# A hybrid RWKV-7 and latent-attention block on 8 cores: the latent chunk moved ahead of the last value chunk, substitution on one engine, own tokens' work reordered, state by head

## The chip, the cores and the metric

The kernel runs on eight cores of one Trainium2 chip, as one launch. Each core makes the output for 128 of the 1024 tokens. It works on a window of 1024 tokens that ends with its own 128 and is padded in front, so no core waits for another. The metric is device microseconds of the slowest core. A core has TensorE (PE), VectorE (DVE), ScalarE (ACT), GpSimd (POOL) and SyncE (SP), which here only issues DMA. Each runs its own program in the order written; they meet through semaphores.

## The reference, cut to what matters

```python
def reference(x, ...):
    u = rms_norm(h, norm_mix)
    z_rwkv, c_q, c_kv, k_rope, gate_a, gate_b = split(u @ w_in)
    z_rwkv = z_rwkv + (previous_token(z_rwkv) - z_rwkv) * mu_shift
    zr, zk, zv, zw, za, zg = split(z_rwkv)
    y_a = rwkv7_branch(...)          # 8 heads of 64: the recurrence below
    y_b = mla_branch(...)            # 8 heads: attention on latents
    h = h + (sigmoid(gate_a) * y_a + sigmoid(gate_b) * y_b) @ w_out
    h = h + square(relu(rms_norm(h, norm_ffn) @ w_ff_up)) @ w_ff_down
    return rms_norm(h, norm_final)

# the recurrence, for each token and head, state is 64x64
state = state * w_t + (state @ a_t) b_t^T + v_t k_t^T
y_t = state @ r_t

# latent attention
q = rms_norm(c_q, q_norm) @ w_uq            # 64 + 32 rotated columns a head
k, v = split(rms_norm(c_kv, kv_norm) @ w_ukv)
o = softmax(causal(q @ [k, rope(k_rope)]^T * scale)) @ v
```

## The kernel before

The recurrence is done by chunks of 64 tokens. Each chunk and head has a lower triangular 64x64 matrix L; with 16 chunks and 8 heads there are 128 of them. (I + L) is inverted in 32x32 blocks: the two diagonal blocks by substitution, one system on each of the 128 partitions, and the rest by 32x32 matmuls. The work goes in stages.

- **Projections** (to 170 us). Ten chunks of 128 columns, each for the 1024 tokens, as 48 matmuls (`project`, line 1321): 0 for the decay and rate inputs, then k and v of four groups of 128 columns in turn (1 to 8), last the 128 latent columns (`KV_CHUNK`, 9). VectorE scales and mixes a finished chunk; ScalarE evaluates sigmoids and exponentials; SP loads the next chunk's weights and GpSimd splits them in two parts. Between chunks TensorE makes the loras (`lora`), squares' sums of k (`k_sums`, line 1335) and the L products (`l_products`, line 1351). ScalarE takes an L product out of PSUM into `lst` (`evac_l`), and six DMAs (`store_l`, lines 397 and 399) put it into DRAM by system. Those of the last group are issued on ScalarE's queue.
- **Own tokens** (170 to 226 us). Five own slots hold weights for the core's 128 tokens: `cq` (slot 0), r (1 and 2, two groups of columns each), the gate g (3), the gate's second weights (4). The latent's norm (`csq`, `head_sums`, `crn`) gives `cT`; from it and `w_uk`, `w_uv` come the keys of eight heads and the values; `w_uq` gives q, which is rotated. `lp`, the triangular systems one a partition, is loaded when all products are stored.
- **Substitution** (`substitute`, lines 415 and 417). For each of 31 rows a product and a sum over all earlier columns and later rows. The diagonal block b=0 is done by VectorE: 11 rows before q's rotation, 11 before the row maxima, and 4 in each of three heads of attention. Block b=1 is done by GpSimd at the same time. The results are `xs`, and `zt`, a transposed copy.
- **Attention** (226 to 274 us). For each head the scores, their row maximum on VectorE (line 1107), exponentials on ScalarE, transposes (line 1512) and the product with the values (line 1519).
- **Inverse** (274 to 307 us). `xs` and `zt` are written to DRAM (lines 475, 476, 480) and gathered from there into `xall` and `x11g` by 128-byte pieces, 64 systems by 32 rows a transfer (lines 469, 482); the blocks l21 come from the stored L products (line 473). GpSimd zeroes half of `xall` first (line 554). Then 32x32 products (lines 1544 and 1557).
- **Scan** (307 to 423 us) over the chunks, with `growth` products (line 1636), a state product (line 1649) and products that need the masked `lak` (line 1606); between them the gates' matmuls. Then the output and the **feed-forward**.

All buffers are placed by hand. In the kernel before, `xs` lies at 158 and 182 KB of a partition and `xall` at 166 KB. The places and the order of every engine's program are written out; nothing reorders them.

Of the kernel before, what the change touches and what calls it, by code (L numbers as in the profile page):

```python
# [13 lines left out]
ALU = mybir.AluOpType  # L14
ACT = mybir.ActivationFunctionType
# [23 lines left out]
ROWS_BEFORE_Q = 11  # L39
ROWS_BEFORE_SCORES = 22  # L40
ROWS_OF_HEAD = 4
HEADS_WITH_ROWS = -((ROWS_BEFORE_SCORES - BL + 1) // ROWS_OF_HEAD)
# [32 lines left out]
KV_CHUNK = NZ - 1  # L75


def k_chunk(c):
    return 1 + 2 * c


def v_chunk(c):
    return 2 + 2 * c
# [3 lines left out]
OWN_LOADS = 5  # L87

# [22 lines left out]
def program(nc, a, out):  # L111
# [14 lines left out]
    with ctx:  # L126
# [73 lines left out]
        slots = [place(x, f"own_slot{n}", [P, 8 * KB]) for n, x in enumerate((190.125, 22, 30, 198.125, 62))]  # L200
# [5 lines left out]
        cT = place(186.125, "cT", [P, T])  # L206
        csq, crn = place(54, "csq", [P, T]), place(58, "crn", [P, T])
# [3 lines left out]
        xprod = place(162.0625, "xprod", [P, 2, 256])  # L211
# [19 lines left out]
        grow = place(46, "grow", [P, 2, RC, P])  # L231
# [97 lines left out]
        s_xd, s_xst = ([sem(f"{x}{b}") for b in range(2)] for x in ("inverse_done", "inverse_stored"))  # L329
# [10 lines left out]
        s_tr, TR = sem("transposed_once"), {"cq": 1, "kr": 2, "q": 3, "o": 5, "y": 6, "merged": 8, "h": 10}  # L340
        s_ev, EV = sem("evacuated_once"), {"cq": 1, "kr": 2, "q": 3, "g": 5, "bonus": 6, "qT": 7, "o": 9, "y": 10, "merged": 12}
        s_u = sem("up_weights_loaded")
# [59 lines left out]
        def identity(ops, chain, eng, b):  # L402

            chain(eng, ops.memset(xs[b][:], 0.0))
            chain(eng, ops.memset(xs[b][:].rearrange("p s t -> p (s t)")[:, 0:BL * BL:BL + 1], 1.0))

        def substitute(eng, ops, chain, b, rows):

            eng.wait_ge(s_lp, 16)
            for r in rows:  # L410
                cols, later_rows = r + 1, BL - 1 - r
                shape = [P, cols, later_rows]
                prod = xprod[:, b, 0:cols * later_rows].rearrange("p (s t) -> p s t", t=later_rows)
                later = xs[b][:, 0:cols, r + 1:BL]
                chain(eng, ops.tensor_tensor(prod, lp[:, b, r, r + 1:BL].unsqueeze(1).to_broadcast(shape),  # L415
                                             xs[b][:, 0:cols, r:r + 1].to_broadcast(shape), ALU.mult))
                chain(eng, ops.tensor_tensor(later, later, prod, ALU.add))

        with nc.Block() as block:

            @block.sync
            def _(sp):
# [14 lines left out]
                for w in range(2, NZ):  # L437
                    sp.wait_ge(s_pj, w - 1)
                    sp.dma_start(w_raw[w % 2][:], a["w_z"][w]).then_inc(s_w[w % 2], 16)
                    if w >= 8:  # L440
                        store_l(sp, sp, w - 8)

                def load_own(n):
                    sp.dma_start(slots[n][:], a["w_own"][n]).then_inc(s_o[n], 16)
# [3 lines left out]
                sp.wait_ge(s_pj, NZ)  # L448
                load_own(1)
                store_l(sp, sp, 2)  # L450
                for n in range(2, OWN_LOADS):
                    load_own(n)
                sp.dma_start(w_uk[:], a["w_uk"]).then_inc(s_u, 16)
                sp.dma_start(w_uq[:], a["w_uq"]).then_inc(s_u, 16)
                sp.dma_start(w_uv[:], a["w_uv"]).then_inc(s_u, 16)
# [4 lines left out]
                sp.wait_ge(s_op, OUT_G)  # L460
# [9 lines left out]

                sp.wait_ge(s_xz, 1)
                for m in range(2):
                    sp.dma_start(xall[CH * m:CH * m + BL, :, BL:CH], l21_dram[m].rearrange("s c n t -> s (c n) t")).then_inc(s_xl, 16)
                sp.wait_ge(s_xd[0], 1)
                sp.dma_start(x_dram[:, :, 0].rearrange("n m s t -> (n m) (s t)"), xs[0][:].rearrange("p s t -> p (s t)")).then_inc(s_xst[0], 16)
# [120 lines left out]
            def _(act):  # L596
# [31 lines left out]
                def part_mix(w):  # L628

                    act.wait_ge(s_ze, w + 1)  # L630
                    if w:
                        act.wait_ge(s_mix, w)
# [1329 lines left out]
```

## Time and profile before

| | |
|---|---|
| runs, us | 551.55 median of 3 (551.09 to 552.47) |
| the profiled execution's own time | 555.48 |
| its span on the slowest core (core 6) | 553.7 |
| spans of the cores | 539.2 to 553.7 |
| mean granted TensorE clock | 0.939 on core 6, 0.952 to 0.958 on the others |
| busy on core 6 | PE 490.7 (89%), DVE 321.0 (58%), ACT 286.8 (52%), POOL 116.0 (21%) |

Times count from the start of core 6's span. A busy share is a mean over stages which differ; the rows further down are therefore taken by stage. In the timelines, the brackets at the end of a row give the engine's idle time ahead of it and what ended it.

### The profile page before, as it was taken

Reading aid. Unit: us, or ns where it says so; the run is one execution under the profiler, and the core shown is the slowest. Engines: PE = TensorE matmul, PEld = TensorE weight load, DVE = VectorE, ACT = ScalarE, POOL = GpSimd, SP = SyncE. Lnnn points to the kernel's source line nnn. Section 1 sums busy time; section 2 is a strip of 40 time slices with the busy share of each in tenths; the row PEclk is TensorE's granted clock in tenths of the full one; section 3 lists DMA queues with packets and bytes.
Section 4 is the critical chain, followed back from the end, with each engine's and each line's share of the span. In section 5 each row is a group of like instructions: output and inputs, shape, how many; then the busy total and the mean of one; then the engine's idle time right before and its main releaser. Section 6 shows DMA issues by size and latency. Waiting matters only on the chain.

```text
span 553.7 us, 9488 instructions; the slowest of 8 cores (539.2 to 553.7 us)
## 1 busy us (share of the span) xinstructions
PE 490.7 (89%) x3986; PEld 362.3 (65%) x3986; DVE 321.0 (58%) x505; ACT 286.8 (52%) x401; POOL 116.0 (21%) x126
## 2 busy tenths in 40 slices
PE   0999899799998679489839899999997999999995
PEld 0557577678787534267836588888885457777773
DVE  2987748694855167975311333343455568888852
ACT  4945744767573187333311445555533647776731
POOL 1022023322302038820100332333380000000000
PEclk9999799899999879979956799999999999999998
DMA  8811020013326963005894022273207989999601
GB/s 209 254 39 38 0 75 20 21 38 67 68 77 129 296 159 57 0 0 125 188 243 170 2 77 79 78 298 161 78 3 250 346 333 304 321 336 339 277 1 39
DMA packets 39565, 77.45 MB, mean 140 GB/s; under 512 B 30593, under 2 KB 30593, under 8 KB 35169
## 3 DMA queue, kind: packets, MB, share of 16 engines
q1 hardware_dynamic: 36354, 76.44, 44.1%
q10 hardware_dynamic: 3168, 0.39, 0.5%
q8 instruction: 32, 0.52, 0.4%
q14 instruction: 11, 0.09, 0.1%
HBM read 72.24 MB, written 3.67 MB: 137 GB/s over the span
## 4 chain that ended last, share of the span: by engine, by line
PE 71%; DVE 12%; ACT 8%; issue 4%; ACTq 3%; DMA 1%; POOL 0%; SPq 0%; DVEq 0%
PE bank L1321 15%; PE bank L1839 9%; PE bank L1817 5%; PE bank L1684 4%; PE bank L1621 3%; PE bank L1822 3%; PE bank L1785 3%; PE bank L1500 2%; PE bank L1519 2%; PE bank L1649 2%; PE bank L1565 2%; ACT kT L741 2%; ACTq L399 2%; PE bank L1639 2%; PE bank L1636 2%
## 5 line engine op out<-in xcount | busy, mean ns | idle before, releaser
L1321 PE MATMUL bank<-u_hi,w_hi 128*128 128x512 f32 x160 | 66.8, 417 | 12.5 <-DVE u_lo L948 12.5
L1244 DVE TENSOR_TENSOR ff_lo<-ff,ff_hi 128x1024 fp32r<-128x1024 f32 x56 | 64.9, 1220 | 13.5 <-ACT ff_hi L874 13.5
L874 ACT ACTIVATE ff_hi<-ff 128x1024 fp32r<-128x1024 f32 x56 | 54.7, 1049 | 22.0 <-PE bank L1839 16.2
L1321 PE MATMUL bank<-u_hi,w_lo 128*128 128x512 f32 x160 | 65.0, 406 | 0.0
L1321 PE MATMUL bank<-u_lo,w_hi 128*128 128x512 f32 x160 | 64.7, 404 | 0.0
L572 POOL TENSOR_TENSOR wgate_lo<-wgate,wgate_hi 128x512 fp32r<-128x512 f32 x24 | 34.2, 1453 | 98.0 <-ACT wgate_hi L800 98.0
L1321 PEld LDWEIGHTS bank<-u_hi,w_hi 128*128 128x128 f32 x160 | 31.4, 196 | 25.8 <-issue 18.0
L1321 PEld LDWEIGHTS bank<-u_lo,w_hi 128*128 128x128 f32 x160 | 31.2, 195 | 7.5
L1321 PEld LDWEIGHTS bank<-u_hi,w_lo 128*128 128x128 f32 x160 | 31.4, 196 | 7.2 <-issue 0.2
L549 POOL CAST w_hi<-w_raw 128x1024 fp32r<-128x1024 f32 x8 | 9.8, 1222 | 106.1 <-DMA w_raw<-in_w_z 106.1
L1817 PE MATMUL bank<-ff_hi,hT_hi 128*128 128x512 f32 x64 | 25.9, 405 | 0.5 <-ACT hT_hi L900 0.5
L1178 DVE TENSOR_TENSOR grow<-bank,cst 64x256 f32<-64x256 f32 x30 | 12.7, 422 | 22.4 <-PE bank L1639 22.2
L1817 PE MATMUL bank<-ff_lo,hT_hi 128*128 128x512 f32 x64 | 25.1, 392 | 0.0
L633 ACT ACTIVATE za<-zs,omm 128x1024 f32<-128x1024 f32 x9 | 10.3, 1149 | 25.9 <-DVE zs L984 25.9
L768 ACT ACTIVATE probs<-bank,stat 128x1024 f32<-128x1024 f32 x8 | 8.9, 1115 | 28.6 <-DVE stat L1108 28.5
L1839 PE MATMUL bank<-ff_hi,fT_hi 128*128 128x512 f32 x48 | 22.6, 470 | 0.0
L415 POOL TENSOR_TENSOR xprod<-lp,xs 128x31 f32<-128x31 f32 (+15 forms) x31 | 16.6, 535 | 26.7 <-DMA lp<-l_spill 24.4
L551 POOL TENSOR_TENSOR w_lo<-w_raw,w_hi 128x1024 fp32r<-128x1024 f32 x8 | 21.9, 2738 | 0.6
L1187 DVE TENSOR_TENSOR state<-bank,lam 128x256 f32<-128x256 f32 x15 | 6.3, 419 | 22.6 <-PE bank L1649 22.6
L1415 PE MATMUL bank<-uown,own_slot 128*128 128x129 f32 (+1 forms) x96 | 13.2, 301 | 6.7 <-DMA own_slot<-in_w_own 5.9
L1839 PE MATMUL bank<-ff_hi,fT_lo 128*128 128x512 f32 x48 | 18.9, 394 | 0.0
L1839 PE MATMUL bank<-ff_lo,fT_hi 128*128 128x512 f32 x48 | 18.9, 393 | 0.0
(323 smaller groups left out, 1119.7 us busy)
## 6 DMA issues: line engine op xcount, KB each, us to landing
ff<-in_w_ff_up SPq DMA_DIRECT2D x8, 2048.0 KB, 12.7
ff<-in_w_ff_down SPq DMA_DIRECT2D x8, 2048.0 KB, 11.6
wgate<-in_w_gate SPq DMA_DIRECT2D x8, 1024.0 KB, 5.5
w_raw<-in_w_z SPq DMA_DIRECT2D x10, 512.0 KB, 3.6
own_slot<-in_w_own SPq DMA_DIRECT2D x5, 1024.0 KB, 7.7
xT<-in_xT SPq DMA_DIRECT2D x8, 512.0 KB, 11.1
wout<-in_w_out SPq DMA_DIRECT2D x2, 2048.0 KB, 14.3
wo_mla<-in_w_o_mla SPq DMA_DIRECT2D x1, 2048.0 KB, 13.8
```

Source lines behind the costliest of these rows:

```text
L415: chain(eng, ops.tensor_tensor(prod, lp[:, b, r, r + 1:BL].unsqueeze(1).to_broadcast(shape), xs[b][:, 0:cols, r:r + 1].to_broadcast(shape) ...
L551: nc.gpsimd.tensor_tensor(w_lo[w % 2][:], w_raw[w % 2][:], w_hi[w % 2][:].bitcast(F32), ALU.subtract).then_inc(s_wl, 1)
L572: nc.gpsimd.tensor_tensor(wgate_lo[n % GATE_SLOTS][:, k, :], wgate[n % GATE_SLOTS][:, k, :], wgate_hi[k][:].bitcast(F32), ALU.subtract).th ...
L874: nc.scalar.activation(ff_hi[n % FF_HIS][:, piece], ff[n % FF_SLOTS][:, piece], ACT.Copy).then_inc(s_wh, 1)
L1244: nc.vector.tensor_tensor(ff_lo[n % FF_SLOTS][:, piece], ff[n % FF_SLOTS][:, piece], ff_hi[n % FF_HIS][:, piece].bitcast(F32), ALU.subtrac ...
L1321: ins = mm(ps[2 * b + g], st[b][:, k, :], mv[:, k, t], start=(k == 0 and m == 0), stop=(k == KD - 1 and m == 2))
L1621: ins = mm(ps[e // 4][other(m), e % 4 * P:(e % 4 + 1) * P], xall[own(m), system(e // 2, e % 2, i), :], wsb[own(m), i % 2, e].rearrange("p ...
L1684: ins = mm(ps[4], st, w, start=(half == 0 and k == 0 and m == 0), stop=(half == 1 and k == G_PIECES - 1 and m == 2))
L1785: ins = mm(ps[5 + g], mT[:, k, :], wout[j][:, k % 4, g * HALF:(g + 1) * HALF], start=(k == 0), stop=(k == KD - 1))
L1817: mm(ps[3 + nb % 2], hT_hi[:, k, :], w[:, k, :], start=(k == 0 and m == 0), stop=False)
L1822: ins = mm(ps[3 + nb % 2], hT_lo[:, k, :], w_h[:, k, :], start=False, stop=(k == KD - 1))
L1839: ins = mm(ps[5 + g], st[:, nb % 2, k, :], w[:, k, columns_], start=(nb == 0 and at == 0 and m == 0), stop=(nb == NB - 1 and at == FB // P ...
```

## The change

**Chunks.** The latent columns become chunk 8 and the last v group chunk 9. `project` takes a table of pieces that TensorE does in the midst of a chunk. The L product of group 1 and the squares of group 2 go to step 5 of group 2's k chunk; the L product of group 2 and the squares of group 3 to steps 7 and 13 of the latent chunk; the latent's sums and the last L product to steps 7 and 12 of the last v chunk.

**Loads.** All stores of L products are on SP. `lp` comes ahead of `w_uk`, own slot 2, `w_uq`, 3, `w_uv` and 4, in this order, and each of the three weights gets a semaphore of its own. Slots 3 and 4 are loaded only as far as they are used.

**Substitution.** Both blocks are in one instruction on VectorE, over `xs` with a dimension for the block: rows 0 to 9 ahead of r's second half, 10 to 15 ahead of g, 16 and 17 ahead of the rotation, 18 to 21 ahead of the row maxima, and 3 in each of the heads 0 to 2. `xs` lies now at 170 KB, under `xall`, so that zeroing `xall` and the two l21 gathers wait until `xs` and `zt` are stored.

**Own tokens.** r's second half, g and the values are placed among the keys.

**State by head.** The state product is made by head, on 64x64 quadrants; `grow` keeps just these.

```diff
-ROWS_BEFORE_Q = 11
-ROWS_BEFORE_SCORES = 22
-ROWS_OF_HEAD = 4
+ROWS_BEFORE_R, ROWS_BEFORE_G, ROWS_BEFORE_Q, ROWS_BEFORE_SCORES, ROWS_OF_HEAD = 10, 16, 18, 22, 3
...
-KV_CHUNK = NZ - 1
+KV_CHUNK = NZ - 2
+K_AT, V_AT = (1, 3, 5, 7), (2, 4, 6, 9)
...
-        xs = [place(x, f"xs{b}", [P, BL, BL]) for b, x in enumerate((158, 182.125))]
+        xs = place(170.0625, "xs", [P, 2, BL, BL])
...
-        grow = place(46, "grow", [P, 2, RC, P])
+        grow = place(46, "grow", [P, 2, RC, RH])
...
-        def substitute(eng, ops, chain, b, rows):
+        def substitute(rows):
             for r in rows:
                 cols, later_rows = r + 1, BL - 1 - r
-                shape = [P, cols, later_rows]
+                shape = [P, 2, cols, later_rows]
...
+                dch(nc.vector, nc.vector.tensor_tensor(prod, lp[:, :, r, r + 1:BL].unsqueeze(2).to_broadcast(shape),
+                                                       xs[:, :, 0:cols, r:r + 1].to_broadcast(shape), ALU.mult))
+                dch(nc.vector, nc.vector.tensor_tensor(later, later, prod, ALU.add))
...
                 sp.wait_ge(s_pj, NZ - 1)
                 load_own(0)
-                sp.wait_ge(s_pj, NZ)
+                sp.wait_ge(s_ab, RC)
                 load_own(1)
-                store_l(sp, sp, 2)
+                store_l(sp, sp, 3)
...
+                sp.wait_ge(s_xd, 1)
...
+                sp.wait_ge(s_xst, 48)
                 sp.wait_ge(s_xz, 1)
...
-                identity(nc.gpsimd, pch, pool, 1)
-                substitute(pool, nc.gpsimd, pch, 1, range(BL - 1))
-                nc.gpsimd.memset(stat[:, 60:61], 0.0).then_inc(s_xd[1], 1)
+                pool.wait_ge(s_kvp, NH + NT)
+                pool.wait_ge(s_xst, 48)
+                nc.gpsimd.memset(xall[:, :, 0:BL], 0.0).then_inc(s_xz, 1)
...
-                evac_l(RC - 1)
-                store_l(act, nc.scalar, RC - 1)
...
-                for c in range(1, RC):
-                    project(k_chunk(c), *((lambda: k_sums(0), KD) if c == 1 else ()))
-                    pe.wait_ge(s_rc, c)
-                    lora(c, 0, 4, s_prw)
-                    if c >= 2:
-                        pe.wait_ge(s_le, c - 1)
-                    lora(c, 1, 6, s_pra)
-                    project(v_chunk(c))
-                    pe.wait_ge(s_sga, c + 1)
-                    l_products(c - 1)
-                    k_sums(c)
-                project(KV_CHUNK)
+                project(k_chunk(1), {KD: lambda: k_sums(0)})
+                loras(1)
+                project(v_chunk(1))
+                project(k_chunk(2), {5: lambda: l_and_sums(1)})
+                loras(2)
+                project(v_chunk(2))
+                l_and_sums(2)
+                project(k_chunk(3))
+                loras(3)
+                project(KV_CHUNK, {7: l_of_2, 13: lambda: k_sums(3)})
+                project(v_chunk(3), {7: latent_sums, 12: last_l})
...
                     for c in range(RC):
-                        ins = mm(ps[(2, 7)[n % 2]][:, 256 + c * RH:256 + (c + 1) * RH], grow[:, n % 2, c, :], state[:, n % 2, c, :],
-                                 start=False, stop=True, skip_group_check=True)
+                        for hd in range(2):
+                            ins = mm(ps[(2, 7)[n % 2]][head(hd), 256 + c * RH:256 + (c + 1) * RH], grow[head(hd), n % 2, c, :],
+                                     state[head(hd), n % 2, c, :], start=False, stop=True, skip_group_check=True)
```

Four places in the engines' programs follow, before and after apart. The first is SP's queue behind the own slots 0 and 1, before; `in_w_own` are the weights for own tokens, `l_spill` the L products in DRAM.

```order
L444 DMA own_slot<-in_w_own 128x2048 x3
L453 DMA w_uk<-in_w_uk 128x512
L454 DMA w_uq<-in_w_uq 128x1536
L455 DMA w_uv<-in_w_uv 128x512
L458 DMA lp<-l_spill 128x2048 [waits L_slot1_stored,L_slot0_stored]
L461 DMA kT<-in_pad 1x8192 [waits own_projected]
L464 DMA kT<-kT 32x7x1024 [waits evacuated_once]
L473 DMA xall<-l_spill 32x64x32 [waits inverse_zeroed]
```

The same place after, from the last stores of the last L product (`lst` is its copy in SBUF) on:

```order
L403 DMA l_spill<-lst 32x16x32 x2
L405 DMA l_spill<-lst 32x16x32
L458 DMA lp<-l_spill 128x2048 [waits L_slot1_stored,L_slot0_stored]
L461 DMA w_uk<-in_w_uk 128x512 [waits chunk_projected]
L449 DMA own_slot<-in_w_own 128x2048
L463 DMA w_uq<-in_w_uq 128x1536
L449 DMA own_slot<-in_w_own 128x1280
L465 DMA w_uv<-in_w_uv 128x512
L449 DMA own_slot<-in_w_own 128x1024
L467 DMA kT<-in_pad 1x8192
```

`lp` now follows these stores at once, and own slots and up-projection weights, which stood ahead of it, stand behind it in turn.

The second place is SP's queue around the inverse, before:

```order
L473 DMA xall<-l_spill 32x64x32 [waits inverse_zeroed]
L473 DMA xall<-l_spill 32x64x32
L475 DMA x_spill<-xs 128x1024 [waits inverse_done0]
L476 DMA x_spill<-zt 128x1024
L469 DMA xall<-x_spill 32x64x32 [waits inverse_stored0]
L469 DMA xall<-x_spill 32x64x32
L480 DMA x_spill<-xs 128x1024 [waits inverse_done1]
L482 DMA x11g<-x_spill 32x64x32 x2
L469 DMA xall<-x_spill 32x64x32 [waits inverse_stored1]
L469 DMA xall<-x_spill 32x64x32
```

After:

```order
L479 DMA x_spill<-xs 128x1024 [waits inverse_done]
L479 DMA x_spill<-xs 128x1024
L480 DMA x_spill<-zt 128x1024
L484 DMA xall<-l_spill 32x64x32 [waits inverse_zeroed,inverse_stored]
L484 DMA xall<-l_spill 32x64x32
L475 DMA xall<-x_spill 32x64x32 x4
L488 DMA x11g<-x_spill 32x64x32 x2
```

The two gathers from `l_spill` stood ahead of the stores of `xs` and now stand behind all three of them and behind the zeroing; the other six gathers follow in a row.

The third place is VectorE's program at the first row maximum (`TENSOR_REDUCE stat<-bank`), before; `xprod` and `xs` are the substitution's product and sum:

```order
L417 TENSOR_TENSOR xs<-xs,xprod 128x21x11 [waits dve_chain]
L415 TENSOR_TENSOR xprod<-lp,xs 128x220 [waits dve_chain]
L417 TENSOR_TENSOR xs<-xs,xprod 128x22x10 [waits dve_chain]
L1107 TENSOR_REDUCE stat<-bank 128x1 [waits scores,dve_chain]
L1108 TENSOR_SCALAR stat<-stat 128x1 [waits dve_chain]
L1107 TENSOR_REDUCE stat<-bank 128x1 [waits scores]
L1108 TENSOR_SCALAR stat<-stat 128x1 [waits dve_chain]
L1114 COPY pT<-bank 128x512 [waits probs_transposed]
L415 TENSOR_TENSOR xprod<-lp,xs 128x207 [waits L_by_system]
L417 TENSOR_TENSOR xs<-xs,xprod 128x23x9 [waits dve_chain]
```

After:

```order
L420 TENSOR_TENSOR xprod<-lp,xs 128x462 [waits dve_chain]
L422 TENSOR_TENSOR xs<-xs,xprod 128x2x21x11 [waits dve_chain]
L420 TENSOR_TENSOR xprod<-lp,xs 128x440 [waits dve_chain]
L422 TENSOR_TENSOR xs<-xs,xprod 128x2x22x10 [waits dve_chain]
L1127 TENSOR_REDUCE stat<-bank 128x1 [waits scores,dve_chain]
L1128 TENSOR_SCALAR stat<-stat 128x1 [waits dve_chain]
L1127 TENSOR_REDUCE stat<-bank 128x1 [waits scores]
L1128 TENSOR_SCALAR stat<-stat 128x1 [waits dve_chain]
L1134 COPY pT<-bank 128x512 [waits probs_transposed]
L420 TENSOR_TENSOR xprod<-lp,xs 128x414
L422 TENSOR_TENSOR xs<-xs,xprod 128x2x23x9 [waits dve_chain]
```

22 rows stand ahead of the maximum in both, but a row now holds both blocks (the 2 in 128x2x22x10) and so twice the elements.

The fourth place is TensorE's program around the keys (`cT,w_uk`), before; `uown,own_slot` are own tokens' products, `w_uq,cqT` is q, `krr,cst` the rotated key columns:

```order
L1442 MATMUL bank<-cst,cqn 128x128 [waits own_evacuated]
L1442 MATMUL bank<-cst,cqn 128x128
L1448 MATMUL bank<-krr,cst 32x512 [waits own_evacuated,k_rope_rotated]
L1448 MATMUL bank<-krr,cst 32x512
L1455 MATMUL bank<-cT,w_uk 128x512 [waits L_evacuated,cT_ready,up_weights_loaded]
L1455 MATMUL bank<-cT,w_uk 128x512 x3
L1455 MATMUL bank<-cT,w_uk 128x512 [waits kv_evacuated] x4
L1471 MATMUL bank<-w_uq,cqT 128x512 [waits own_evacuated,evacuated_once]
L1471 MATMUL bank<-w_uq,cqT 128x512
L1471 MATMUL bank<-w_uq,cqT 128x256 x2
```

After:

```order
L1492 MATMUL bank<-cst,cqn 128x128 [waits chunk_scaled,own_evacuated]
L1492 MATMUL bank<-cst,cqn 128x128
L1464 MATMUL bank<-cT,w_uk 128x512 [waits L_evacuated,evacuated_once,cT_ready,w_uk_loaded]
L1464 MATMUL bank<-cT,w_uk 128x512 x3
L1456 MATMUL bank<-uown,own_slot 128x129 [waits evacuated_once,chunk_scaled,own_slot2_loaded]
L1456 MATMUL bank<-uown,own_slot 128x129 x7
L1464 MATMUL bank<-cT,w_uk 128x512 [waits kv_evacuated] x2
L1456 MATMUL bank<-uown,own_slot 128x129 [waits own_evacuated,own_slot2_loaded]
L1456 MATMUL bank<-uown,own_slot 128x129 x7
L1464 MATMUL bank<-cT,w_uk 128x512 [waits kv_evacuated] x2
L1512 MATMUL bank<-w_uq,cqT 128x512 [waits own_evacuated,w_uq_loaded]
L1512 MATMUL bank<-w_uq,cqT 128x512
```

The keys now wait for `w_uk` alone and begin ahead of r's second half, whose two products stand among them.

## Rows read from the trace of the kernel before

**Rows 1.** Windows of core 6: length, each engine busy, PEclk, DMA share, GB/s.

```profile
170.00:201.40 31.40, 21.71 (x187) 17.23 (x185) 9.37 (x18) 10.00 (x20) 3.92 (x5) 0.91 0.85 235
...
273.60:307.40 33.80, 23.89 (x534) 16.43 (x534) 6.23 (x9) 7.32 (x13) 1.84 (x2) 0.65 0.66 196
```

**Rows 2.** Timeline of PE, 192 to 238: start, duration, instruction, count, idle before.

```profile
192.31 3.91 PE L1415 MATMUL bank<-uown,own_slot 128*128 128x129 f32 x32 [0.82 <-DVE rT L1077]
...
201.43 9.27 PE L1455 MATMUL bank<-cT,w_uk 128*128 128x512 f32 x16
...
225.78 1.98 PE L1500 MATMUL bank<-kT,qT 97*128 97x512 f32 x4 [0.73 <-ACT qT L762]
...
237.42 1.97 PE L1512 MATMUL bank<-cst,probs 128*128 128x128 f32 x8 [7.49 <-ACT probs L768]
```

**Rows 3.** Timeline of DVE, 208 to 250, same columns.

```profile
208.62 0.65 DVE L415 TENSOR_TENSOR xprod<-lp,xs 128x207 f32<-128x207 f32 x1
...
215.33 0.29 DVE L1099 TENSOR_TENSOR rope_t<-qn,cosv 128x128 f32<-128x128 f32 x1 [2.62 <-ACT qn L753]
...
217.82 0.28 DVE L1102 TENSOR_TENSOR qn<-rope_t 128x128 f32<-128x128 f32 x1
...
234.71 1.22 DVE L1107 TENSOR_REDUCE stat<-bank 128x1 f32<-128x1024 f32 x1
...
239.18 0.36 DVE L415 TENSOR_TENSOR xprod<-lp,xs 128x207 f32<-128x207 f32 x1
...
249.99 0.20 DVE L415 TENSOR_TENSOR xprod<-lp,xs 128x31 f32<-128x31 f32 x1
```

**Rows 4.** Timeline of POOL, 172 to 202.

```profile
172.95 1.80 POOL L554 MEMSET xall<- 128x2048 f32 x1 [21.21 <-DVE zb L1061]
...
201.34 0.25 POOL L415 TENSOR_TENSOR xprod<-lp,xs 128x31 f32<-128x31 f32 x1 [24.35 <-DMA lp<-l_spill]
```

**Rows 5.** Timeline of ACT and its queue, 175 to 192.

```profile
175.11 1.02 ACT L665 ACTIVATE lst<-bank 128x1024 f32<-128x1024 f32 x1
...
182.72 8.64 ACTq L399 DMA_DIRECT2D l_spill<-lst  x1
```

**Rows 6.** Timeline of SP's queue, 196 to 197.

```profile
196.54 0.33 SPq L458 DMA_DIRECT2D lp<-l_spill  x1
```

**Rows 7.** Timeline of PE, 273 to 285.

```profile
273.63 1.89 PE L1544 MATMUL bank<-x11g,xall 32*32 32x32 f32 x106
...
280.66 3.62 PE L1544 MATMUL bank<-x11g,xall 32*32 32x32 f32 x128 [5.14 <-issue]
```

**Rows 8.** Timeline of SP's queue, 251 to 269: issue start, issue time, transfer.

```profile
251.55 0.35 SPq L475 DMA_DIRECT2D x_spill<-xs  x1
...
257.22 1.66 SPq L469 DMA_DIRECT2D xall<-x_spill  x2
...
265.31 2.81 SPq L469 DMA_DIRECT2D xall<-x_spill  x2
```

**Rows 9.** Timeline of PE in the projections, at 100.

```profile
100.37 0.80 PE L1335 MATMUL bank<-av_r,bones_r 128*128 128x512 f32 x1 [2.96 <-DVE rn_lo L1027]
```

**Rows 10.** Window of one chunk's matmuls, line 1321: length, PE busy, PEclk.

```profile
102.20:113.90 11.70, 11.66 (x48) 0.95 0.00 0
```

**Rows 11.** Stores of L products, line 397: issues in ns, then landings.

```profile
L397 SPq DMA_DIRECT2D l_spill<-lst x12: 432/548/2420, 129.1 to 173.6; - x12
...
DMA to landing us min/median/max: 2.7/4.3/17.6
```

**Rows 12.** Timeline of PE in the scan, 343 to 349.

```profile
343.55 1.00 PE L1649 MATMUL bank<-state,grow 128*128 128x64 f32 x8
...
344.48 1.96 PE L1621 MATMUL bank<-wsb,xall 64*64 64x128 f32 x32
...
348.36 0.68 PE L1636 MATMUL bank<-kbn,qsb 64*64 64x64 f32 x16
```

**Rows 13.** Gathers of l21, line 473: landings of the two issues.

```profile
DMA to landing us min/median/max: 8.0/8.9/9.8
```

More of the change, by code:

```diff
@@ L197, in program @@
         sq_hi, rn_lo = av_r[:, :, 0, RC - 1, :], place(182.125, "rn_lo", [P, T], F32R)
-        slots = [place(x, f"own_slot{n}", [P, 8 * KB]) for n, x in enumerate((190.125, 22, 30, 198.125, 62))]
+        slots = [place(x, f"own_slot{n}", [P, OWN_COLS[n]]) for n, x in enumerate((190.125, 178.0625, 62, 198.125, 80))]
         cqT = place(where["wau"], "cqT", [P, QL // P, OWN])
@@ L328, in program @@
         s_lp = sem("L_by_system")
-        s_xd, s_xst = ([sem(f"{x}{b}") for b in range(2)] for x in ("inverse_done", "inverse_stored"))
+        s_xd, s_xst = sem("inverse_done"), sem("inverse_stored")
         s_xz, s_xl = sem("inverse_zeroed"), sem("inverse_loaded")
@@ L745, in evac_kv @@
                     ins.then_inc(s_kve, 1)
[L747 to L748 removed]
+                own_part(OUT_R, P)
+                own_part(OUT_R + 1, P)
+                act.wait_ge(s_tr, TR["cq"])
+                for k in range(QL // P):
+                    ins = nc.scalar.activation(cqT[:, k, :], ps[3][:, k * OWN:(k + 1) * OWN], ACT.Copy, scale=col("q_norm", k))
+                ins.then_inc(s_ev, 1)
+                for q in range(4):
+                    evac_kv(q)
+                own_part(OUT_R + 2, P)
+                evac_kv(4)
+                evac_kv(5)
+                own_part(OUT_R + 3, P)
+                evac_kv(6)
+                evac_kv(7)
+                ach(act, nc.scalar.activation(stat[:, 1:2], stat[:, 0:1], ACT.Ln, scale=1.0 / QL, bias=eps[:, 0:1]))
+                ach(act, nc.scalar.activation(stat[:, 2:3], stat[:, 1:2], ACT.Exp, scale=-0.5))
                 act.wait_ge(s_qp, 1)
@@ L986, in mix @@
                 def mix(w, dst):
-                    dve.wait_ge(s_zm, w + 1)
-                    mu = col("mu_z", w)
-                    if w in [k_chunk(c) for c in range(RC)]:
-                        c = (w - 1) // 2
+                    dve.wait_ge(s_zm, mixed_before(w) + 1)
+                    mu = col("mu_z", mixed_before(w))
+                    if w in K_AT:
+                        c = K_AT.index(w)
                         for m in range(2):
@@ L1472, in _ @@
                 ins.then_inc(s_qp, 1)
+                pe.wait_ge(s_o[3], 16)
+                w = slots[3][:, 0:KD * LORA_G].rearrange("p (k d) -> p k d", d=LORA_G)
+                transposed(OUT_G, w[:, :, 0:P], P)
+                transposed(OUT_G + 1, w[:, :, P:LORA_G], G_TAIL)
+                pe.wait_ge(s_uv, 16)
+                for q in range(NH, NH + 5):
+                    keys_or_values(q)
                 pe.wait_ge(s_o[4], 16)
                 pe.wait_ge(s_sgt, 1)
-                pe.wait_ge(s_ev, EV["kr"])
                 w = slots[4][:].rearrange("p (k d) -> p k d", d=RD)
@@ L1484, in _ @@
                 ins.then_inc(s_bp, 1)
-                for q in range(NH, NH + NT):
+                for q in range(NH + 5, NH + NT):
                     keys_or_values(q)
@@ L1900 @@
     zg = 3 * RD + 2 * LORA
-    starts = [zw] + [x for c in range(RC) for x in (zk + c * P, zv + c * P)]
+    starts = [zw] + [zk + K_AT.index(w) * P if w in K_AT else zv + V_AT.index(w) * P for w in range(1, NZ) if w != KV_CHUNK]
     mu = v["mu_shift"][0]
```

307 lines of the change are left out of this document (164 added, 143 removed).

## The prediction

> **What bounds the kernel now.** I read the windows by stage first, then the timelines of the engines where TensorE idles, then what SP's queue carries there. TensorE is busy nearly throughout but for two places. The block from 273.6 to 307.4 has it at work for 23.89 of 33.8 us, at a granted clock of 0.65 [rows 1]. And at 225.78 it makes the first scores, yet waits 7.49 for the first head's probabilities [rows 2], since VectorE still substitutes and reduces the first row maximum only at 234.71 [rows 3]. That substitution, one half on VectorE and one on GpSimd, could not begin before `lp` landed, at 201.3 [rows 4]. `lp` was late because the stores of the last L product went out on ScalarE's queue behind own slots and up-projection weights: the product was evacuated at 176.13, but a single issue lasted 8.64, to 191.36 [rows 5], and `lp` was issued at 196.54 [rows 6]. After attention the inverse's products start at 273.63 with no wait [rows 7]. Their gathers were issued from 257.22, the last pair from 265.31 [rows 8], and land only just ahead: TensorE's path and the transfers' path are nearly tied there.
>
> **1. `lp` earlier.** At the end of the second k chunk TensorE idles, 2.96 of it for the squares [rows 9]; the change puts such work inside the next chunk. Most of that is given back, as the second half of the next loras still waits for an evacuation on ScalarE; I leave 0.7 to 1.5. A chunk's 48 matmuls take 11.7 [rows 10]. The last k's square sums move from behind chunk 8 to 13/16 of it: 2.2 earlier, 2.9 to 3.7 with the 0.7 to 1.5. The last L product stood behind the last chunk and `cq`, and stands at 12/16 of it: 2.9 and `cq`'s products earlier, less the latent sums put ahead of it. I take 4.6 for its evacuation (bounds 2.9 and 6): done at 171.5 and not at 176.13 [rows 5]. Its six stores follow one own slot alone. One issues in 0.43 to 0.55 and lands in 2.7 to 4.3 [rows 11], so six take 5.4 to 7.6, and `lp`, now ahead of the weights, another 4.8 (196.54 to 201.34 [rows 4, 6]). It lands between 181.7 and 183.9, taken 182.7: **18.5 earlier**.
>
> **2. Substitution on one engine.** VectorE's 62 instructions get twice the elements, and GpSimd's 62 go. With GpSimd idle a 128x207 took 0.36 and a 128x31 0.20; beside GpSimd a 128x207 took 0.65 [rows 3]. That is 0.17 fixed, 0.95 ns an element alone and 2.3 beside it, and 0.04 between two. Row r has (r+1)(31-r) elements a half; over two halves and two instructions all rows have 21,824, which makes 20.7 + 62 x 0.21 = 33.7; rows 0 to 21 have 17,204: 16.3 + 9.2 = 25.6. No row shows both halves in one instruction, so the price lies between 0.95 and 2.3; I take 0.95, since GpSimd has nothing to do in this stretch any more. Beside the rows VectorE has rope, 2.8 [rows 3], and six mixes and products of like size, say 2.7. From 182.7 it is through 22 rows at 214, with up to 1.5 of waiting at 215.5.
>
> TensorE's side: from the first keys (201.43) to the first scores (225.78) it took 24.4 [rows 2]. Keys can now start when `w_uk`, next behind `lp`, has landed: 0.26 MB at the 235 GB/s of that stretch [rows 1], near 184. Two r and two g products, 3.9 a pair [rows 2], now lie among them. Their slots land near 188 and 194 by the same rate. 184 + 24.4 + 7.8 = 216.2. So this side is the later, by little: row maximum at 216.5 against 234.71, **18.2 earlier**. From there attention took 38.9 to its end and now ends near 255.4. The rows within heads 0 to 2 cost 3.4, 2.8 and 1.9 by the same price (before 3.1, 2.4 and 0.5), beside a head's 4.9 (38.9 over eight); `zt` follows at 234, where the first store showed it ready at 251.5 [rows 8].
>
> **3. The inverse waits for transfers.** `xall` now lies over `xs`, so its zeroing and the two gathers of l21, which lay under attention, must follow the stores of `xs` and `zt`. Two stores took 251.55 to 257.22 [rows 8]; a third makes it 7.2. The memset is 1.8 on GpSimd [rows 4]. Then come eight gathers. Six and a store took 257.22 to at most 273.63 [rows 7, 8]: 2.3 each if the store counts as one, 2.7 if not, so 18.7 to 21.9, taken 19.5. With 0.7 of hand-overs: 234 + 7.2 + 1.8 + 19.5 + 0.7 = 263.2, **10.4 before** the 273.63 of now. So 7.8 of attention's 18.2 turn into a new wait on TensorE, from 255.4 to 263.2. It queues nothing else that could run there; behind it stand the 256 products, and through them the scan.
>
> Behind the wait the block keeps its work. Its clock was 0.65 [rows 1]; with a pause of 7.8 ahead of it I add 1 (0 to 2). The stall of 5.14 inside it, for which no wait is shown [rows 7], may stay or go: 0 to 5 less, not in the centre. `wo_mla` stays behind the gathers in the queue, 2.1 MB at 235 GB/s, so lands near 272; its first use follows the 256 products and a part of the next. I count nothing for it; without the stalls that cover shrinks and it could cost up to 2.
>
> **4. State by head.** Each of 14 state products (16 chunks less two) has four 128x128 weights, eight records, shown with 1.00; 16 records of 64x64 are shown with 0.68 [rows 12]. Eight products of 64x64 are 16 such records: 0.32 less, times 14 is 4.5, and if the two halves run beside each other more. Part falls into waits for masked products, so 3.5 (0 to 5.3). The Trainium skill ("TensorEngine Tiling (Array Packing)", Tiling Modes, Key Properties) says that changing the tiling mode drains TensorE; the product stood between a 128x128 and a 64x64 group and still does, so the number of changes is unchanged and the sum is the same by it. If a drain took all that a product saves, the sum would be 3.5 less.
>
> **Sum.** -10.4 + 1.0 - 3.5 = -12.9 on an execution of 555.48 (span 553.7): 542.6. The median of the runs, 551.55, lies 3.9 under that execution, so the prediction is 551.55 - 12.9, **538.5**.
>
> **The rivals.** *Gathers dear* (slower): a pair of these gathers lasted up to 9.8 to its landing while other transfers ran [rows 13], 5 each. Eight at 5 are 40 in place of 19.5, and the time is 559. It decides from 4.1 each, where the products start at 276.1, 2.5 later than now, which is what the state products give less the 1 for the clock. Against it: 2.3 to 2.7 in the same queue for the same pieces, alone as they will be. Between 2.7 and 4.1 lies a *half gain*, 540 to 550. *VectorE pays 2.3 ns* for the double form: 29 more, `zt` at 263, 567; from 1.55 ns on there is no gain. For it: the shape is in no row. Against it: the 2.3 stood only beside GpSimd. *The states give nothing*: 542. *Better overlap* of the gathers, so that the chain takes under 21.4: products at attention's end, 530.7. *The stores still queue*, as long as before: `lp` about 14 later, 553; the order of the queue speaks against it.
>
> **How the numbers follow.** The forecast 0.60 (533 to 543), states nothing 0.14, better overlap 0.05, half gain 0.09, gathers dear 0.06, VectorE dear 0.03, stores queued 0.03. About 0.3%, 1.7 us, is what a measurement of this kernel can tell from no change. Faster is 0.60 + 0.14 + 0.05 + 0.09 = 0.88; gathers dear and VectorE dear give slower, with some near their deciding points and the queued stores the same: 0.04 same, 0.08 slower. The range, 531 to 547, leaves out the dear cases, the queued stores and the upper part of the half gain.
>
> **What would show it.** `lp` landing near 183 and keys from 184; instructions of 128x414 near 0.56; the row maximum near 216.5; `zt` near 234; a pause of about 8 on TensorE ahead of the 32x32 products, ended by a gather, and their start near 263; a state product shown with 0.7. It fails if that pause is over 20, if an element of the double form costs over 1.55 ns, or if own slots land after 196 and hold r or g back.

## The result

The changed kernel takes 545.52 us (median of 4 runs, 544.16 to 546.43) beside 551.78 of the kernel before (551.09 to 552.47): a ratio of 0.9885, 95% interval 0.9855 to 0.9914. It is 6.3 us faster, where 12.9 was forecast. The profiled execution took 544.62. Some executions of the later runs on other chips were disturbed; ratios leave them out, and where none is given here too few were left, and only the trace is used.

The spans of the cores spread wider than before (539.2 to 553.7 there):

```profile
core 0: 530.6 us, clock 0.949
...
core 2: 542.8 us, clock 0.943
...
core 4: 542.1 us, clock 0.942
...
core 6: 537.4 us, clock 0.946
core 7: 522.2 us, clock 0.963
```

Over all eight, the mean span fell by 11.2, from 545.3 to 534.1. The time counts the slowest core, which is now core 2. Its timeline of TensorE, to be laid beside [rows 2, 7]:

```profile
188.28 4.64 PE L1464 MATMUL bank<-cT,w_uk 128*128 128x512 f32 x5 [4.75 <-DMA w_uk<-in_w_uk]
...
220.18 1.98 PE L1550 MATMUL bank<-kT,qT 97*128 97x512 f32 x4 [0.78 <-ACT qT L769]
...
225.20 0.98 PE L1562 MATMUL bank<-cst,probs 128*128 128x128 f32 x7 [0.87 <-ACT probs L775]
...
277.09 6.39 PE L1594 MATMUL bank<-x11g,xall 32*32 32x32 f32 x231 [17.91 <-DMA x11g<-x_spill]
285.82 0.85 PE L1594 MATMUL bank<-x11g,xall 32*32 32x32 f32 x25 [2.34 <-issue]
```

The wait of 7.49 for the first probabilities is gone, scores come 5.6 earlier, and a wait of 17.91 for the last gather stands where there was none. On core 0 the same wait is 6.41, and on the eight it is 6.4 to 17.9:

```profile
261.78 6.39 PE L1594 MATMUL bank<-x11g,xall 32*32 32x32 f32 x231 [6.41 <-DMA x11g<-x_spill]
```

VectorE on core 2, beside [rows 3]: an addition over both blocks, the first row maximum, and `zt`.

```profile
195.28 0.59 DVE L422 TENSOR_TENSOR xs<-xs,xprod 128x414 f32<-128x414 f32 x1
...
222.49 1.23 DVE L1127 TENSOR_REDUCE stat<-bank 128x1 f32<-128x1024 f32 x1 [1.60 <-PE bank L1552]
...
238.73 1.06 DVE L1145 COPY zt<-xs 128x1024 f32<-128x1024 f32 x1
```

SP's queue on core 2, beside [rows 6, 8]: `lp`, the stores, the gathers of l21 and of the rest, and the first bulk load behind them (a *bulk load* here is a weight load of 1 to 2 MB).

```profile
180.58 0.34 SPq L458 DMA_DIRECT2D lp<-l_spill  x1
...
239.82 0.82 SPq L479 DMA_DIRECT2D x_spill<-xs  x2
240.68 1.80 SPq L480 DMA_DIRECT2D x_spill<-zt  x1
247.94 2.44 SPq L484 DMA_DIRECT2D xall<-l_spill  x2
250.42 9.19 SPq L475 DMA_DIRECT2D xall<-x_spill  x4
259.65 4.98 SPq L488 DMA_DIRECT2D x11g<-x_spill  x2
264.68 3.00 SPq L490 DMA_DIRECT2D wo_mla<-in_w_o_mla  x1
```

`lp` took 7.0 to land there:

```profile
DMA to landing us min/median/max: 7.0/7.0/7.0
```

The landings of the two `x11g` gathers, on core 2 and then on core 0:

```profile
DMA to landing us min/median/max: 8.2/11.6/15.0
```

```profile
DMA to landing us min/median/max: 4.6/5.3/6.0
```

On core 2 the last one took 15.0, on core 4 it took 15.3; on the other six 4.6 to 8.6. These two cores are the two slowest of the execution, by 4.2 and more. The record of single DMA packets shows how core 2's gather was held up: by 269.7 all but 64 of its 128-byte packets had started, and these 64 went out singly until 276.6, among 107 packets of 16 KB of the load behind. On core 0 the last 64 took 0.2 us.

Stage windows of core 2 (columns as in [rows 1]): the wait, then the inverse's block, which with 24.8 is 9.0 shorter than core 6's before.

```profile
259.20:277.10 17.90, 0.01 (x2) 0.02 (x2) 0.69 (x1) 0.00 (x0) 0.95 (x1) 0.59 0.77 171
277.10:301.90 24.80, 22.46 (x532) 16.09 (x533) 5.54 (x8) 7.23 (x13) 0.00 (x0) 0.67 0.59 196
```

One result was not foreseen. The second half of group 2's loras waits 4.10 for ScalarE's evacuation (PE, core 2), as the prediction allowed; but the last L product is evacuated only at 173.5 (ACT, core 2), beside 176.13 on core 6 in [rows 5]:

```profile
113.45 0.80 PE L1346 MATMUL bank<-av_r,wup_hi 128*128 128x512 f32 x1 [4.10 <-ACT lst L664]
```

```profile
172.52 1.01 ACT L664 ACTIVATE lst<-bank 128x1024 f32<-128x1024 f32 x1
```

Means over the eight cores, each stage against the same one before:

| mean over cores, us | before | after | gain | forecast |
|---|---|---|---|---|
| last L product evacuated | 175.3 | 173.7 | 1.6 | 4.6 |
| first row of the substitution | 200.8 | 186.7 | 14.1 | 18.5 |
| first row maximum | 233.2 | 220.4 | 12.8 | 18.2 |
| `zt` ready | 249.6 | 237.7 | 11.9 | 17.5 |
| inverse's products start | 271.9 | 267.8 | 4.1 | 10.4 |
| the latest core's start | 274.2 | 278.6 | -4.4 | 10.4 |
| products to scan | 29.2 | 26.7 | 2.6 | -1.0 |
| scan, to the gates' end | 114.2 | 109.8 | 4.4 | 3.5 |

4.1, 2.6 and 4.4, with 0.1 in the rest, are the mean core's 11.2.

### The profile page after: what moved, and what is told of

It is laid out like the page before. It is cut to its first block, busy times and chain, and to the rows that moved or that the text cites. A ratio compares the mean times of both kernels' runs of the same rounds, so it can differ in the third digit from the quotient of the medians.

```text
span 542.8 us, 9655 instructions; the slowest of 8 cores (522.2 to 542.8 us)
## 1 busy us (share of the span) xinstructions
PE 479.4 (88%) x4098; PEld 350.6 (65%) x4098; DVE 322.7 (59%) x505; ACT 289.0 (53%) x403; POOL 80.2 (15%) x60
## 4 chain that ended last, share of the span: by engine, by line
PE 56%; DVE 15%; ACT 12%; DMA 7%; issue 4%; SPq 3%; POOL 1%; DVEq 0%; ACTq 0%; POOLq 0%
PE bank L1890 9%; PE bank L1868 5%; PE bank L1338 5%; PE bank L1735 4%; DMA x11g<-x_spill 3%; PE bank L1873 3%; PE bank L1671 3%; PE bank L1836 3%; PE bank L1464 2%; PE bank L1615 2%; SPq L475 2%; DVE zb L1068 2%; PE bank L1689 2%; PE bank L1686 2%; PE bank L1656 2%
## 5 line engine op out<-in xcount | busy, mean ns | idle before, releaser
L553 POOL CAST w_hi<-w_raw 128x1024 fp32r<-128x1024 f32 x8 | 10.4, 1295 | 110.4 <-DMA w_raw<-in_w_z 110.4
L1868 PE MATMUL bank<-ff_hi,hT_hi 128*128 128x512 f32 x64 | 25.9, 405 | 0.5 <-ACT hT_hi L907 0.5
L1594 PE MATMUL bank<-x11g,xall 32*32 32x32 f32 x256 | 7.2, 236 | 20.2 <-DMA x11g<-x_spill 17.9
L1594 PEld LDWEIGHTS bank<-x11g,xall 32*32 32x32 f32 x256 | 7.0, 152 | 20.5 <-DMA x11g<-x_spill 18.0
L420 DVE TENSOR_TENSOR xprod<-lp,xs 128x62 f32<-128x62 f32 (+15 forms) x31 | 16.3, 525 | 4.3 <-DMA lp<-l_spill 3.5
```

Of the source, the lines that this page charges most:

```text
L420: dch(nc.vector, nc.vector.tensor_tensor(prod, lp[:, :, r, r + 1:BL].unsqueeze(2).to_broadcast(shape), xs[:, :, 0:cols, r:r + 1].to_broadc ...
L1868: mm(ps[3 + nb % 2], hT_hi[:, k, :], w[:, k, :], start=(k == 0 and m == 0), stop=False)
```

## Experiments

Measured values are ratios to the kernel before, run in the same call, with a 95% interval.

Two theories stood after this. **A**: the last gathers are stretched on single cores by the bulk loads that the same core issues behind them, and such a core sets the time. **B**: the memory, or the other cores' traffic, is slow for whichever core comes late. For the late systems: **C**, the wait at group 2's loras; **D**, the chain of VectorE and ScalarE in a group.

**Bulk loads held.**

```diff
                 sp.wait_ge(s_sc, NH // 2)
+                sp.wait_ge(s_xl, 128)
                 sp.dma_start(wo_mla[:], a["w_o_mla"]).then_inc(s_wo, 16)
```

> The changed kernel, with one wait more on SP's queue: the output weights of the attention branch, and the norm and gate weights behind them in the queue, are issued only when all eight gathers of the inverse have landed. Theory A (a core's own bulk loads, issued right behind the last gather, stretch that gather by up to 10 us on the cores that are late): from zt to the first 32x32 product no core takes more than 30 us (now 25.8 to 37.3), the products start by 270 on every core (now up to 278.6) and the time is 537 to 541 us. Rival B (the loads of the other seven cores do it, or the memory is simply slow for late cores): the longest chain stays near 37 and the time stays 544 to 547 us. In both, the weights land some 10 us after the gathers, so up to 3 us may be lost at the first product that needs them.

Measured: 0.9755 (0.9709 to 0.9801), without the changed kernel beside it. From `zt` to the products no core took over 27.8, against 25.8 to 37.3 in the trace above. Later, on a chip with the changed kernel beside it:

> All bulk loads held until the gathers have landed. Theory A1 (stretched gathers cost the slowest core, and only in some executions): no last gather over 9 us, spread of the cores' starts at the products under 13 us, 1 to 4 us under the changed kernel. Rival: the later output weights take it all back, within 1 us.

Measured: 0.9727 (0.9702 to 0.9751); the changed kernel there 0.9761 (0.9734 to 0.9789), so 1.9 us, with intervals that overlap. The last two gathers on core 5, and that core's products:

```profile
DMA to landing us min/median/max: 5.4/5.9/6.3
```

```profile
267.66 6.39 PE L1595 MATMUL bank<-x11g,xall 32*32 32x32 f32 x231 [8.45 <-DMA x11g<-x_spill]
277.44 0.85 PE L1595 MATMUL bank<-x11g,xall 32*32 32x32 f32 x25 [3.39 <-issue]
...
298.58 0.64 PE L1625 MATMUL bank<-cst,av 128*128 128x128 f32 x4
```

Over all traces, the last gather took 10 us or more on 12 of 88 cores (eleven traces) where the output weights follow directly in the new order, and at most 8.4 on all 40 cores where they are held, although other cores, done earlier, were then loading theirs. With the packets above that bears out A's first half against B: the core's own load stretches the gather. It does not always do so: in the two traced kernels with the old order (the kernel before, and that with the state by head alone) the same load stood 1 to 3 us behind the last gather, which took at most 7.5 on 16 cores. A's second half, that such a core sets the time, is borne out in part: nine of the eleven traces have a stretched gather, and in five of them such a core is the slowest, in a sixth it is level with the slowest. What the slowest core gains by the hold is mostly spent in the block, which is 27.8 to 30.9 with the hold against 25.9 to 30.5 in the traced execution beside it.

**Which bulk load.** Only norm rows and gate weights held:

```diff
                 sp.wait_ge(s_ev, EV["qT"] + 1)
+                sp.wait_ge(s_xl, 128)
                 sp.dma_start(lnw[:], a["ln_w"].partition_broadcast(P)).then_inc(s_ln, 16)
...
                 sp.wait_ge(s_pv, NH)
+                sp.wait_ge(s_xl, 128)
```

> Only the norm rows and gate weights held until the gathers have landed; the output weights (2 MB) follow the last gather as in the changed kernel. Theory A2 (the output weights directly behind the last gather stretch it): one to three cores still have a last gather of over 12 us, time as the changed kernel's. Rival A3 (the gate weights, another 2 MB, do it): no chain over 30 us, time 2 to 5 us under the changed kernel.

No ratio. In the trace two cores had last gathers of 10.9 and 11.4, short of the 12 expected, and chains (from `zt` to the products) of 32.6 and 33.1, where A3 had none over 30. The first, on core 2:

```profile
DMA to landing us min/median/max: 7.0/9.0/10.9
```

The gate weights were issued only after these landings, so in this one trace the output weights alone sufficed (A2).

**The control, beside three of the runs here.**

> The changed kernel unaltered, measure of the three beside it: 0.975 to 0.992 of the kernel before.

Measured: 0.9761 (0.9734 to 0.9789), or 13.3 us. In this call the changed kernel gives twice what it gave in the first, and about what was forecast. Of the 6.9 us between the two gains, 2.5 lie in the kernel before, which was slower here (554.3 in the mean for 551.8), and 4.3 in the changed kernel. Its executions here lie 7.6 above the mean of their cores (540.9 and 533.3); in the first call they lie 12 above it (545.5 and 533.6). Its mean core is the same in both; the slowest one is not. In the one execution traced there, the slowest were the two cores with 15 us gathers; here the slowest core had 10.4.

**The l21 gathers back under attention.** `xs` goes to 182 KB, outside `xall`; its identity follows r's second product, and zeroing and the two gathers precede the stores.

```diff
-        xs = place(170.0625, "xs", [P, 2, BL, BL])
+        xs = place(182.125, "xs", [P, 2, BL, BL])
...
+                sp.wait_ge(s_xz, 1)
+                for m in range(2):
+                    sp.dma_start(xall[CH * m:CH * m + BL, :, BL:CH], l21_dram[m].rearrange("s c n t -> s (c n) t")).then_inc(s_xl, 16)
                 sp.wait_ge(s_xd, 1)
```

> The changed kernel, with the substituted rows placed at 182 KB and no longer under the gathered matrix: zeroing and the two l21 gathers run during attention again, as in the kernel before, and six gathers remain behind the stores. Theory E (the chain of transfers sets the start of the inverse's products, and each transfer in it counts): the chain from zt to the products shrinks by 6 to 8 us on every core (mean 30.1 now, then 22 to 24), and the time is 537 to 540 us. Rival F (only the stretched last gather of the late cores counts, and it is stretched whatever stands ahead of it): the mean chain shrinks but the longest stays over 33, and the time is 542 to 546 us.

> l21 gathers and zeroing under attention again. Theory E (each transfer of the chain counts): the products start 6 to 8 us earlier on the mean core, 5 to 9 us under the changed kernel beside it. Rival: the block behind them grows by as much, since output and gate weights do not come earlier: under 3 us.

Measured: 0.9695 (0.9635 to 0.9755) and, beside the control, **0.9651** (0.9626 to 0.9676): 6.1 us under the changed kernel and 19.4 under the kernel before. The chain from `zt` is 19.7 to 24.5 in the first trace. In the second it is 22.5 on the mean core, for 28.8 in the control; the products start 5.1 earlier, where 6 to 8 were expected, as `zt` came 1.1 later. There, on core 0, TensorE hardly waits; on core 3 the last gather took 13.9 and the wait is 9.14:

```profile
255.80 5.62 PE L1596 MATMUL bank<-x11g,xall 32*32 32x32 f32 x231 [0.78 <-DMA x11g<-x_spill]
```

```profile
267.95 6.39 PE L1596 MATMUL bank<-x11g,xall 32*32 32x32 f32 x231 [9.14 <-DMA x11g<-x_spill]
```

So E holds (each transfer counts), and a stretched gather can still occur with fewer transfers ahead of it; the longest chain is 28.5, not the 33 of F.

**Both, and output weights early.** First with the hold; then with the output weights and norm rows issued ahead of the stores:

```diff
+                sp.wait_ge(s_sc, NH // 2)
+                sp.dma_start(wo_mla[:], a["w_o_mla"]).then_inc(s_wo, 16)
+                sp.wait_ge(s_ev, EV["qT"] + 1)
+                sp.dma_start(lnw[:], a["ln_w"].partition_broadcast(P)).then_inc(s_ln, 16)
+                sp.dma_start(lnb[:], a["ln_b"].partition_broadcast(P)).then_inc(s_ln, 16)
                 sp.wait_ge(s_xd, 1)
```

> l21 gathers under attention, all bulk loads held until the gathers have landed. Theory K (the output weights then land late, and the block behind the gathers grows by what the gathers gain): no last gather over 9 us, time within 2 us of 0.965 of the kernel before, which the same without the hold reached. Rival: 3 to 5 us under it.

> l21 gathers under attention, output weights and norm rows issued ahead of the stores. Theory K: the weights land by 248; no product waits for them and the block from the first 32x32 product to the scan takes 22 to 25 on every core; 2 to 5 us under 0.965 of the kernel before. Rival (the 2 MB hold up the stores): stores land 2 us or more later than 6.2 after zt, and the time is 0.965 or more.

Measured: 0.9622 (0.9556 to 0.9688) with the hold, which does not part from 0.9651. With the weights early there is no ratio, and the 2 to 5 us that K expected do not show (median 542.7 beside 541.4). The weights land by 244 and the block is 23.4 to 26.6, 24.7 on the mean core, near K's 22 to 25. But the last store lands 6.8 to 9.4 behind `zt`, where it was 6.1 to 6.4 without the early weights, and the last gather, with the gate weights now next behind it, took 14.7 on core 3:

```profile
271.48 6.39 PE L1596 MATMUL bank<-x11g,xall 32*32 32x32 f32 x231 [13.76 <-DMA x11g<-x_spill]
```

**The lora wait (C or D).**

```diff
+                    if c == 1:
+                        evac_l(0)
                     act.wait_ge(s_rc, c + 1)
...
-                    if 0 < c < RC - 1:
+                    if 1 < c < RC - 1:
                         evac_l(c - 1)
```

> The changed kernel, with one evacuation on ScalarE moved: the first L product is taken out of PSUM ahead of the roots of the second group's norm, not behind them. Theory C (the wait of 3.2 to 4.1 us that the second half of group 2's loras has for it, with the 6.8 us at half clock behind it, is why the last L product is hardly earlier than in the kernel before): that wait falls under 0.5, the clock does not fall there, the last L product is evacuated 4 to 5 us earlier (near 169 to 170 in place of 172.5 to 174.9), the first row of the substitution starts 4 to 5 earlier, and the time is 540 to 542.5 us. Rival D (the chain of VectorE and ScalarE from the squares of k to the last L product sets its time, so nothing is gained there): substitution starts where it does now and the time is 544 to 547 us.

Measured: 0.9822 (0.9759 to 0.9886), or 542 on the scale of the first call. That lies where C expected it, but the changed kernel was not run in that call, so the time decides nothing; the trace does. The last L product is evacuated at 173.4 to 175.9 and not earlier, and substitution starts at 187.1 on the mean core, for 186.7. The wait of 4.10 is gone, and two others stand a chunk later (PE, core 2):

```profile
124.04 1.16 PE L1370 MATMUL bank<-av,zb 64*64 64x64 f32 x64 [1.90 <-ACT iclr L649]
130.11 0.79 PE L1354 MATMUL bank<-av_r,bones_r 128*128 128x512 f32 x1 [4.91 <-DVE rn_lo L1037]
```

So C's step falls and D's holds here: a group's chain through VectorE and ScalarE sets the pace, and the wait that was removed came back behind it.

**Weights held until the systems have landed.**

```diff
                 sp.wait_ge(s_pj, NZ)
+                sp.wait_ge(s_lp, 16)
                 sp.dma_start(w_uk[:], a["w_uk"]).then_inc(s_uk, 16)
```

> The keys', q's and values' weights and own slots 2 to 4 held until the triangular systems have landed. Theory J (the systems' transfer of 5.1 to 7.8 us, against 4.7 in the kernel before, is stretched by the loads issued directly behind it): it takes 4.6 to 5.0 on every core, substitution starts 0.5 to 3 earlier, but keys start up to 1.5 later and the row maximum, set by TensorE's side, stays within 1.5: time as the changed kernel's, within 2 us. Rival (the transfer is long by itself, 128 pieces of 8 KB of a scattered source): it still takes over 5.5 on some cores.

Measured: 0.9868 (0.9830 to 0.9905), 5.9 us slower than the control. On core 0 the systems' transfer takes 6.9 in the control and 6.0 here:

```profile
DMA to landing us min/median/max: 6.9/6.9/6.9
```

```profile
DMA to landing us min/median/max: 6.0/6.0/6.0
```

Over the eight cores it is 4.7 to 6.0, for 4.8 to 7.3 in the control, so most of the length is the transfer's own (the rival). Substitution starts 0.6 earlier on the mean core, the keys 2.0 later, and the row maximum 2.3 later: TensorE's side does set it. For the rest of the 5.9 us the trace gives no cause; J had expected no loss over 2. The opposite order, `w_uk` ahead of `lp` (with l21 under attention):

```diff
+                sp.wait_ge(s_pj, NZ)
+                sp.dma_start(w_uk[:], a["w_uk"]).then_inc(s_uk, 16)
                 for b in range(2):
                     sp.wait_ge(s_ls[b], 16 * 12)
```

> l21 gathers under attention again, and the keys' weights ahead of the triangular systems in SP's queue. Theory G (TensorE's side, from the keys to the first scores, sets the first row maximum by about 1.5 us over VectorE's rows): keys start 4 to 7 us earlier, near 182 to 184, the row maximum 1 to 2 us earlier, time 1 to 2 us under the kernel with l21 alone moved. Rival H (VectorE's rows set it, or the loads of own slots do): row maximum and time the same within 1 us, or later by up to 1 as the systems land after the weights.

No ratio. Keys start at 182.2 to 184.2 on seven cores, and their row maxima are at 218.2 to 221.4, within what the kernel without it shows (217.0 to 224.5): H, the rows or the own slots then take over.

**State by head alone, and all but it.** On the kernel before, the new product and the smaller `grow`; on the changed kernel, the old ones.

```diff
-                        ins = mm(ps[(2, 7)[n % 2]][:, 256 + c * RH:256 + (c + 1) * RH], grow[:, n % 2, c, :], state[:, n % 2, c, :],
+                        for hd in range(2):
+                            ins = mm(ps[(2, 7)[n % 2]][head(hd), 256 + c * RH:256 + (c + 1) * RH], grow[head(hd), n % 2, c, :],
+                                     state[head(hd), n % 2, c, :], start=False, stop=True, skip_group_check=True)
```

> The kernel before, with the state product by head alone. Theory: 14 products shown with 0.65 to 0.7 in place of 1.00, 3.5 to 5 us off the scan, so a time 3.5 to 5 us under that of the kernel before (near 547). Rival: the change of the tiling mode, or a wait of the next products, takes it back: no change, 551 to 552 us.

> The changed kernel with the state product for two heads at once, as before: all of the change but its last part. Theory A (the state product by head gives some 5 us, so that all the rest of the change is worth only 1 to 2 us on the slowest core, although the mean core gains more): 5 to 6 us slower than the changed kernel beside it, 0.995 to 1.000 of the kernel before. Rival (the two parts do not add, as the wait for the gathers is the same and the scan's gain is lost to masked products): 2 us slower at most.

Measured: 0.9903 (0.9873 to 0.9932), that is 5.5 of 565.6 us (3.8 to 7.2). All but it has no ratio; its stage from scan to the gates' end takes 114.1 on the mean core, 110.3 in the changed kernel of the same call. Of 16 records the product is shown with 0.68, as L1636 in [rows 12]; this one is the changed kernel's:

```profile
331.75 0.68 PE L1700 MATMUL bank<-state,grow 64*64 64x64 f32 x16
```

So the rival, that the gain is taken back, falls.

Five more runs repeated these kernels; four of their traces are in the counts above. Two have a ratio: the changed kernel again 1.0114 (0.9899 to 1.0329), and the l21 gathers under attention with output weights early 0.9953 (0.9855 to 1.0052). Both come from a call in which the kernel before took from 551.9 to 589.1, and both are unclear. In the two further traces of the changed kernel a gather over 12 on the slowest core, or on one to three cores, had been expected: one has 14.3, on a core that is not the slowest, the other at most 8.6.

## Why the prediction was wrong

The faster sign held, and so did the range, but the forecast gain was twice the measured one. By its own steps:

1. **`lp` earlier by 18.5**: 14.1 on the mean core. The term that missed is the last L product's evacuation, 4.6 taken, 1.6 measured. I took TensorE's order for its time; the group's chain on VectorE and ScalarE sets it, as the lora run shows. The rest is mostly the systems' transfer: 6.2 on the mean core (4.9 to 7.8), and 4.8 forecast, read on core 6 alone, which had the shortest of the eight before (4.7 to 6.4).
2. **Substitution on one engine**: right in its price. A 128x414 takes 0.59, 0.56 forecast; from the first row to the row maximum it is 33.7 on the mean core, 33.8 forecast (182.7 to 216.5). The row maximum ended with TensorE's side, as forecast, but both sides began about 4 late (on the mean core `lp` landed at 186.7 for 182.7, and the keys began at 187.6 for 184).
3. **The products' start**: the step that failed. It was to come 10.4 earlier; on the mean core it came 4.1 earlier, and on the latest core 4.4 later. On core 2 it is 277.1 and not 263.2: 5.8 from the late `zt` (239.8 for 234), 8.1 from the chain behind it (37.3 for 29.2). The mean chain, 30.1, is close to the forecast, so the mean core's loss here is the late `zt`. I sized the chain by one core and charged the slowest core with it. I took the gathers "alone as they will be" and counted nothing for the 2 MB issued right behind them; with that load there, the last gather took 10 us or more on none to two of eight cores in a trace, and the time is that of the slowest.
4. **The block behind** was to keep its length plus 1. On the slowest core it shrank by 9.0, from 33.8 on core 6 to 24.8 on core 2. Core 6 had a second stall of before, behind the one in [rows 7]:

```profile
289.05 0.80 PE L1544 MATMUL bank<-x11g,xall 32*32 32x32 f32 x22 [4.76 <-issue]
```

On core 2 the only one is 2.34. Stalls of this kind, for which no wait is shown, shrank on every core, from 5.8 to 9.9 in sum before to 1.7 to 4.0; why, no run shows. On the mean core the block lost 4.4 of stalls and gained 1.8 elsewhere, at a granted clock of 0.65 for 0.74, in line with the 1 (0 to 2) of the sum.

From core 6 before to core 2 after the stages add up to the 10.9 between the two executions: 3.5 later at the start, 9.0 less in the block, 4.8 less in the scan, 0.6 less behind it. That the time stayed in the range is thus luck: a start 13.9 late met a block 10.0 shorter than in the sum. The medians are only 6.3 apart, since that of before lies 3.7 under its profiled execution and that of after 0.9 over its own. The sum was set against one execution, whose core 6 had a block 4.5 longer than its mean core, and moved to the median unchanged. Whether the median lacks just that excess is not shown, as no other execution of it was traced in that call.

5. **State by head**: 4.4 for the scan on the mean core, 3.5 forecast, and 5.5 by itself, just over the upper bound of 5.3. By the Trainium skill ("TensorEngine Tiling (Array Packing)", Tiling Modes, Key Properties) a change of mode drains TensorE; with the number of changes unaltered the trace shows no loss, and no run here shows the price of a drain.

Of the rivals, the half gain came nearest, 540 to 550 by gathers of 2.7 to 4.1 each. On core 2 eight gathers took 247.9 to 277.0, 3.6 each. But its mechanism, all gathers dearer, is not what mainly happened: the last one was, on two cores.

What stays open: why the first call's executions lay 12 above their mean core and the later call's 7.6. The one trace of the first shows the stretched gathers on its two slowest cores; of its other three executions there are only spans. Whether other cores' traffic is needed for the stretch besides the own bulk load was not tried by itself. Nor is it shown why the same load stretched no gather of the kernel before to 10 us.

## What to carry to other kernels

Time is that of the slowest of eight cores: a chain of many small transfers on the critical path is priced by its longest landing over all cores, not by one core's mean, and a bulk load issued right behind it is part of that price. To hold the load back gave 1.9 us here, as the weights then came late; to issue it well ahead showed no gain. When the same buffer place is what forces transfers onto the path, look for another place first: that was worth 6 us here. Before a stage of TensorE is moved earlier, follow the chain of the other engines through one period; the wait that was removed here came back a chunk later.

## What the runs showed of the hardware

A gather of 64 by 32 pieces of 128 bytes that lands in 4.6 to 8.6 us on most cores took 15.0 and 15.3 on two when a 2 MB load followed it in the queue; it took 10 or more on 12 of 88 cores with that load behind, and at most 8.4 on 40 cores when the load was held. The state product in 16 records on 64x64 quadrants is shown with 0.68 against 1.00 for 8 records of 128x128 [rows 12]. An addition over two blocks in four dimensions took VectorE 0.59 for 414 elements, where the price from single blocks gave 0.56.
